# Padding lanes of an expert gather: their rows 128.5 table rows apart instead of 128

## The diff under test

The table `away_t` gets a factor and a summand for each of the two keys. For padding lanes the first key is still the lane's number; the second key becomes half of itself plus half of the lane's number. The expert's number, first key x 128 + second key, is converted to an integer. Other lanes have factor 1 and summand 0.

```diff
-        lane_t, away_t = sb("lane_t", [P, 1]), sb("away_t", [P, 2])
+        lane_t, away_t = sb("lane_t", [P, 1]), sb("away_t", [P, 2, 2])
...
-            own(dve.tensor_scalar(away_t[:, 0:1], lane_t[:], first_t[:, 0:1], None, ALU.is_ge))
-            own(dve.tensor_scalar(away_t[:, 1:2], lane_t[:], first_t[:, 0:1], lane_t[:, 0:1], ALU.is_lt, ALU.mult))
+            for c, share in enumerate((1.0, 0.5)):
+                own(dve.tensor_scalar(away_t[:, c, 0:1], lane_t[:], first_t[:, 0:1], share, ALU.is_lt, ALU.mult))
+                own(dve.tensor_tensor(away_t[:, c, 1:2], away_t[:, c, 0:1], lane_t[:], ALU.mult))
+                own(dve.tensor_scalar(away_t[:, c, 0:1], away_t[:, c, 0:1], -1.0, 1.0, ALU.mult, ALU.add))
...
-                    dve.tensor_scalar(B.ix[:, 2 * h0], B.ix_u[:, 2 * h0], away_t[:, 0:1], away_t[:, 1:2], ALU.mult,
-                                      ALU.add)
-                    own(dve.tensor_copy(B.ix[:, 2 * h0 + 1], B.ix_u[:, 2 * h0 + 1]))
+                    for i in range(2):
+                        last = dve.tensor_scalar(B.ix[:, 2 * h0 + i], B.ix_u[:, 2 * h0 + i], away_t[:, i, 0:1],
+                                                 away_t[:, i, 1:2], ALU.mult, ALU.add)
+                    own(last)
```

## What the kernel has to compute

```python
s1, i1 = lax.top_k(s[:, :, 0], K)                 # K = 16 of 128 keys
s2, i2 = lax.top_k(s[:, :, 1], K)
cand = (s1[..., :, None] + s2[..., None, :]).reshape(T, PEER_HEADS, K * K)
cidx = (i1[..., :, None] * NK + i2[..., None, :]).reshape(T, PEER_HEADS, K * K)
top_s, j = lax.top_k(cand, K)
idx = jnp.take_along_axis(cidx, j, axis=-1)       # first key * 128 + second key
gate = jax.nn.softmax(top_s, axis=-1)
...
a = jnp.einsum('td,thkd->thk', xb, u_tab[ib])
w = gb * jax.nn.gelu(a, approximate=False)
return jnp.einsum('thk,thkd->td', w, v_tab[ib])
```

## The kernel as it stood

| | before |
|---|---|
| time, median of 3 runs | 979.11 us (977.0 to 981.13) |
| the profiled execution's own time | 971.41 us |
| its span, slowest core (core 1) | 969.4 us |
| spans of the eight cores | 903.9 to 969.4 us |
| TensorE / VectorE / GpSimd busy | 63% / 52% / 40% |
| moved by DMA, core 1 | 257.16 MB, mean 265 GB/s |
| gathers' queue (q0) | 202.02 MB, 69.2% of the DMA engines' time |
| chain that ended last | DMA 52% of the span: u rows 36%, v rows 14% |

### Profiler output for the unedited kernel

How to read it: one execution, slowest core, us unless ns; L and a number is a source line. 1 busy time by engine, 2 the same in 40 slices (tenths; PEclk the granted TensorE clock), 3 DMA queues, 4 the chain that set the end, 5 groups by cost and what they waited for, 6 DMA issues and landing times.

```text
span 969.4 us, 7690 instructions; the slowest of 8 cores (903.9 to 969.4 us)
## 1 busy us (share of the span) xinstructions
PE 613.7 (63%) x2640; PEld 325.7 (34%) x2640; DVE 508.5 (52%) x1314; ACT 99.1 (10%) x214; POOL 389.3 (40%) x419
## 2 busy tenths in 40 slices
PE   5995998987796765766766565656333566603333
PEld 4985976954452222322222222222011224200000
DVE  1798434843565485636663456453473421374444
ACT  2421131200100001000100001000010013100000
POOL 3060000543347464554654534454556400066650
PEclk9997998788899798887888877788755755955555
DMA  8992029799989999999999999899999999579995
GB/s 257 321 318 96 1 85 315 209 256 240 239 269 294 313 319 316 262 294 297 317 287 294 263 252 270 263 247 282 311 292 317 313 311 319 179 206 330 323 329 204
DMA packets 64613, 257.16 MB, mean 265 GB/s; under 512 B 7312, under 2 KB 7456, under 8 KB 58560
## 3 DMA queue, kind: packets, MB, share of 16 engines
q0 software_dynamic: 55648, 202.02, 69.2%
q1 hardware_dynamic: 8928, 54.66, 17.3%
HBM read 256.52 MB, written 0.13 MB: 265 GB/s over the span
## 4 chain that ended last, share of the span: by engine, by line
DMA 52%; PE 25%; DVE 13%; issue 5%; POOL 4%; ACT 2%; SPq 0%; POOLq 0%; DVEq 0%
DMA u_rows<-u_dram,expert 36%; DMA v_rows<-v_dram,expert 14%; PE ps L684 7%; PE ps L404 4%; PE ps L635 2%; POOL v_rows L359 2%; DVE u_rows L1275 2%; POOL u_rows L359 2%; DMA raw<-stream_dram 1%; DVE tmp L1062 1%; PE ps L417 1%; PE ps L457 1%; PE ps L581 1%; DVE decT L1061 1%; PE ps L512 1%
## 5 line engine op out<-in xcount | busy, mean ns | idle before, releaser
L684 PE MATMUL ps<-v_rows,weight 128*128 128x512 f32 x512 | 300.4, 738 | 161.0 <-DMA v_rows<-v_dram,expert 105.9
L1275 DVE SCALAR_TENSOR_TENSOR u_rows<-u_rows,ps 128x1024 f32<-128x1024 f32 x192 | 233.2, 1220 | 302.5 <-DMA u_rows<-u_dram,expert 300.5
L359 POOL DMA_INDIRECT u_rows<-u_dram,expert x192 | 180.9, 942 | 282.6 <-DVE expert L1252 190.7
L359 POOL DMA_INDIRECT v_rows<-v_dram,expert x192 | 180.4, 939 | 238.1 <-PE ps L684 184.3
L684 PEld LDWEIGHTS ps<-v_rows,weight 128*128 128x128 f32 x512 | 113.3, 235 | 345.1 <-DMA v_rows<-v_dram,expert 223.4
L688 PE MATMUL ps<-v_rows,weight 128*32 128x256 f32 x512 | 65.8, 617 | 141.3 <-DVE weight L1288 89.1
L688 PEld LDWEIGHTS ps<-v_rows,weight 128*32 128x32 f32 x512 | 14.0, 140 | 192.4 <-DMA v_rows<-v_dram,expert 176.8
L904 ACT ACTIVATE gelu<-dot 128x2 f32<-128x2 f32 x96 | 19.0, 203 | 538.6 <-DVE u_rows L1275 538.6
L1288 DVE TENSOR_SCALAR weight<-ident,gelu,gate 128x128 f32<-128x128 f32 x128 | 39.4, 355 | 19.5 <-ACT gelu L904 19.5
L404 PE MATMUL ps<-xT_t,raw 128*128 128x160 f32 (+1 forms) x288 | 42.7, 309 | 0.0
L404 PEld LDWEIGHTS ps<-xT_t,raw 128*128 128x128 f32 x288 | 41.0, 190 | 1.2 <-issue 0.2
(11 more groups left out here) (285 smaller groups left out, 606.6 us busy)
## 6 DMA issues: line engine op xcount, KB each, us to landing
raw<-stream_dram SPq DMA_DIRECT2D x45, 1024.0 KB, 13.7
u_rows<-u_dram,expert POOLq DMA_INDIRECT x192, 18.1
v_rows<-v_dram,expert POOLq DMA_INDIRECT x192, 17.9
ln_par<-ln_dram SPq DMA_DIRECT2D x4, 512.0 KB, 10.4
keys_t<-keys_dram SPq DMA_DIRECT2D x2, 1024.0 KB, 14.8
xT_t<-xT_dram SPq DMA_DIRECT2D x4, 256.0 KB, 8.6
raw<-stream_dram SPq DMA_DIRECT2D x2, 512.0 KB, 11.2
ln_par_b<-ln_b_dram SPq DMA_DIRECT2D x4, 256.0 KB, 11.6
```

Of the source, the lines that this page charges most:

```text
L359: pool.indirect_dma_start(to[:, n % ROWS, :], None, table, bass.IndirectOffsetOnAxis(ap=B.expert[:, u, k:k + 1], axis=0)).then_inc(arrived ...
L684: last = pe.matmul(acc[:, f], B.weight[:, n % ROWS, :], row[:, f], start=first, stop=end, skip_group_check=True)
L1275: dve.scalar_tensor_tensor(r, r, 1.0, h, ALU.mult, ALU.mult, accum_out=B.dot[:, u, k:k + 1]).then_inc(dots, 1)
```

## Measured

The edit saved 4.0% of the run time.

| | before | after |
|---|---|---|
| median | 978.06 us (970.69 to 981.13, 4 runs) | 938.51 us (937.61 to 942.8, 4 runs) |
| ratio | | 0.960, 95% interval 0.950 to 0.970 |
| profiled execution, own time / span | 971.41 / 969.4 us | 937.61 / 935.6 us |

What follows compares the result with a forecast made beforehand. Expert gathers of the first four units on the slowest cores bound the time; core 1 falls to about 929, so core 5's 935.5 plus 7.7 and 2 for the span's edges gives 945 us, range 930 to 972.

Steps and rivals of the forecast that it cites:

- The main cause: Expert gathers, first four units: padding lanes' rows exactly 512 KB apart hold core 1 at 287 GB/s from 300 to 700 us.
- low address bits: Inferred cause in the padding lanes' gathers: equal low address bits crowd one part of the memory; no row shows it.
- The term for the rate: Core 1, 300 to 700 us: at 321 instead of 287 GB/s, 400 us shrink to 358, 42 us less.
- The step that missed: End of the kernel: core 5, untouched at 935.5 us, sets the end; 34 us gained, rest of core 1's gain hidden.
- the 7.7 that were added: Profiled run before was 7.7 us below the median of 979.1; this was added to core 5's 935.5.
- The way to the other side: Gathers: repeated rows are slow and the halved key adds more; 280 GB/s, 410 us, end at 989; slower had chance 0.06.
- The added operations: VectorE key operations, eight times 294 - 168 ns, 1 us in all; four small setup operations, another 1 us.

## Review

### Why the prediction was right

The forecast was 945 us with a range of 930 to 972 and "faster"; measured were 938.5 us, 4.0% less than before.

**The main cause was named, and the runs bear it out.** The forecast said that cores 0 and 1 set the end because their padding lanes fetch rows exactly 512 KB (128 table rows) apart, and that this keeps the DMA engines busy at a low rate. With one set of rows per table, so with equal repeats, the distance alone was varied on one chip: 129 rows apart gave 927.5 us and 327 to 330 GB/s on the two cores, 128 apart gave 1031.7 us and 244 to 247. With all the instructions of the change and the addresses of before the kernel took 961.9 us where before took 960.8. What was inferred as "low address bits" is shown only as far as that: rows at equal offsets modulo 512 KB, fetched together, are slow. Which address bits or which part of the memory it is, no run told.

**The term for the rate held.** The forecast let core 1 go from 287 to 321 GB/s in the 400 us from 300 on, by the rate of core 2; the trace after shows 317 on core 1 and 321 on core 0. From that it made 42 us less for core 1, and 929 us with the added work. Core 1 ended at 935.6, 33.8 us less. The start of 287 GB/s did not hold everywhere: with the addresses of before, cores 0 and 1 moved 308 and 303 GB/s on the chip of that run.

**The step that missed is which core ends last.** The forecast put core 5 at the end, at 935.5 us as before. After the change core 5 took 891.3 us and core 1 was last. The change does not reach core 5. What moved is a stretch of low DMA use at the start of the expert stage. These are the stretches from 210 to 280 us of core 5 before, core 5 after and core 1 after:

```profile
210.00:280.00 70.00, 57.89 (x213) 34.63 (x213) 35.12 (x111) 6.49 (x16) 25.17 (x27) 0.87 0.63 224
```

```profile
210.00:280.00 70.00, 59.96 (x217) 34.15 (x216) 43.81 (x119) 7.28 (x19) 34.14 (x36) 0.95 0.85 280
...
210.00:280.00 70.00, 54.33 (x206) 33.15 (x205) 34.19 (x104) 5.80 (x14) 30.20 (x32) 0.88 0.68 230
```

In the profile before, cores 4 to 7 went through it with their DMA engines 63% to 71% busy, in the profile after cores 0 to 3 did, at 67% to 75%. There it took some of core 1's gain, which before had its engines 95% busy in that stretch.

Which half of the cores has that start goes with the chip, and not with the change. The experiments ran on two chips, called the first and the second here. These are cores 1 and 5 on the first, with one set of padding rows 129 apart, and then on the second, with core 0's padding rows 129 apart and those of cores 1 to 3 128 apart:

```profile
210.00:280.00 70.00, 57.94 (x215) 34.82 (x216) 35.21 (x108) 6.05 (x15) 28.70 (x31) 0.88 0.72 227
...
210.00:280.00 70.00, 58.85 (x214) 33.80 (x213) 43.21 (x120) 7.69 (x21) 31.50 (x34) 0.93 0.84 278
```

```profile
210.00:280.00 70.00, 60.15 (x237) 36.30 (x236) 39.37 (x109) 7.28 (x19) 30.46 (x32) 0.95 0.87 272
...
210.00:280.00 70.00, 58.03 (x215) 34.26 (x213) 35.27 (x108) 6.06 (x15) 27.88 (x30) 0.88 0.65 222
```

In all four profiled kernels of the first chip cores 2 and 3 were 68% to 79% busy there, in both of the second 83% to 91%, with cores 4 to 7 the other way round. Over all executions core 5 took 887 to 912 us on the first chip (but for one at 937.4, with a granted clock of 0.761) and 921 to 940 on the second. The profile before looks like the second chip, the profile after like the first; which chips they had is not on record. On the second chip the forecast's order of ends did come: with padding rows 128 apart but no repeats core 5 ended last with 935.9, with core 0's padding rows 129 apart and core 1's 128 again core 5, with 934.2. That 945 came so close although another core ended last is luck: core 1 after (935.6) and core 5 before (935.5) happen to agree. What causes the stretch stays open; no run looked into it.

**The size of the gain** is less certain than 4.0% sounds, as it compares what look like two chips. Against the 960.8 us that the kernel before took on the first chip, 938.5 is 2.3% less. With core 0's rows alone spread the kernel took 934.4 us there (2.7% less), with one set of rows 129 apart 927.5 (3.5% less). On the second chip, where before took 973.9 us, two other ways to spread the rows took 937.3 and 936.3 (3.8% and 3.9% less). All of these are quotients of medians; an estimate from them for the change on one chip is 2.3 to 3.9%.

**The remaining 6.5 us** are in the main the 7.7 that were added to core 5's span because the profiled execution before lay so far under the median. After, the profiled execution took 937.6 against a median of 938.5. The distance before was mostly that of the slow cores 0 and 1 and not one to be carried over to core 5: in seven executions of the kernel before on one chip the later of cores 0 and 1 ended between 962.3 and 976.0 us, core 5 between 932.2 and 939.9.

**The way to the other side**, repeated rows being the slow thing and the halved key adding more of them (989 us), fell: with every gather of the first four units fetching the same rows, 129 apart, the kernel was the fastest of all, at 927.5 us. The added operations were forecast at 2 us; the sixteen key operations cost 0.4 us more than before instead of 1, and all of them together nothing that shows in the 961.9 against 960.8 us.

**What the forecast did not see** is that the crowding is shared by two cores. It listed 128, 96, 64, 32 padding lanes for cores 0 to 3 and took the lanes of each core as its own affair, though core 1 with 96 was as slow as core 0 with 128, and core 2 with 64 was not slow at all (321 GB/s). With core 0's rows spread and core 1's left, core 1 moved 317 GB/s, against 303 with both as before, and the kernel took 934.4 us where before took 960.8 on the same chip. In the worst pattern, one set of rows 128 apart, core 1 moved 244 GB/s; with core 0's rows alone spread it moved 313, on the other chip. Taken in pairs the counts are 224 and 96 lanes, and the step between slow and not slow is plain: while cores 0 and 1 moved 244 to 247 GB/s, cores 2 and 3 beside them, in the same pattern, moved 312 and 317. The Trainium skill, page "HBM Reference" (its opening lines and Specifications), says that a pair of cores shares one memory domain; the rates of cores 0 and 1 agree with that.

### What to carry to other kernels

When cores of one program differ, compare the DMA share with the GB/s of each in the same stretch: here busy engines at a lower rate (96% at 287 GB/s beside 98% at 321) pointed to the addresses, not to the amount of work. Dummy rows should be spread like real ones: rows at a distance of 512 KB, fetched by 224 lanes of two cores at once, cost a quarter of the rate (247 against 330 GB/s), and one row more in the distance takes that away. Look at the neighbour core as well, as its addresses may be what slows this one, and expect the gain to end where the next core ends: here at some 935 us, although core 1 alone had 42 us to win in one stretch. Compare before and after on one chip: the same kernel took 960.8 us on one and 973.9 on another, a difference of 13 us beside a gain of 22 to 40.

### What the runs showed of the hardware

- A 512 KB distance between rows of 4 KB, the same in every gather, held the DMA at 244 to 247 GB/s in the two cores whose lanes were 224 together, with engines 94% to 99% busy; 516 KB gave 327 to 330 on the same chip. Two cores with 96 such lanes together moved 312 to 317 GB/s.
- Fetching the same 128 rows of a table again and again, 129 rows apart, cost nothing that shows: 327 to 330 GB/s, beside 325 to 330 in the same execution on cores that fetch rows chosen by data.
- Core 1's rate hung on core 0's addresses, its own rows unchanged: 244 GB/s with core 0's rows 128 apart, 313 with them 129 apart (on two chips), and 303 against 317 on one chip with the second keys of before.
- Gathers with rows 128 apart but of different offsets from one gather to the next moved 305 to 308 GB/s: much of the loss is gone as soon as neighbouring gathers differ.
- Chips differ: whatever the kernel, cores 4 to 7 had their DMA engines 81% to 87% busy from 210 to 280 us on one chip and 65% to 77% on another, and core 5 ended some 30 us later there.
